# Reading the samples' keys and values as f32 in the attention stage, without bf16 copies made earlier in device memory

**Profile.** How to read it: one execution, slowest core, us unless ns; L and a number is a source line. 1 busy time by engine, 2 the same in 40 slices (tenths; PEclk the granted TensorE clock), 3 DMA queues, 4 the chain that set the end, 5 groups by cost and what they waited for, 6 DMA issues and landing times.

```text
span 2198.8 us, 35776 instructions; the slowest of 8 cores (2167.5 to 2198.8 us)
## 1 busy us (share of the span) xinstructions
PE 1848.6 (84%) x12738; PEld 1137.4 (52%) x12748; DVE 1042.8 (47%) x2168; ACT 608.0 (28%) x1283; POOL 344.6 (16%) x428
## 2 busy tenths in 40 slices
PE   6991735166999799878979997999999999999994
PEld 2450323034666566655646664666666666666562
DVE  6941358871223900643885435344344333333487
ACT  2120125042112511541453330230131132033244
POOL 2021335000233100112320000000000000000332
PEclk9995877587999999879989998999999999999997
DMA  9639999999777952997035444343442443534613
GB/s 166 106 46 119 122 130 112 114 111 247 129 129 130 168 96 70 313 290 123 6 53 77 67 59 67 58 79 50 86 75 51 72 74 68 87 64 87 114 63 102
DMA packets 64380, 229.67 MB, mean 104 GB/s; under 512 B 6672, under 2 KB 17808, under 8 KB 59472
## 3 DMA queue, kind: packets, MB, share of 16 engines
q0 software_dynamic: 49312, 199.20, 55.8%
q1 hardware_dynamic: 14896, 28.19, 4.3%
HBM read 377.36 MB, written 49.05 MB: 194 GB/s over the span
## 4 chain that ended last, share of the span: by engine, by line
PE 66%; DVE 12%; DMA 10%; issue 6%; another core or an unknown queue 3%; ACT 2%; DVEq 0%; POOL 0%; ACTq 0%; POOLq 0%; SPq 0%
PE psb L838 29%; PE psb L700 14%; PE psb L854 8%; PE psb L525 5%; DVE RT L1165 4%; PE psb L873 3%; DVE TS L1165 2%; DMA wbt<-w_o 2%; DMA ws<-w_glu 2%; DMA WIP<-w_in_p 1%; PE psb L719 1%; PE psb L554 1%; DVE LNT L1165 1%; DMA XPRE<-xp 1%
## 5 line engine op out<-in xcount | busy, mean ns | idle before, releaser
L838 PE MATMUL psb<-AT,ws 128*128 128x364 bf16 (+1 forms) x4128 | 645.4, 318 | 2.0 <-DVE UE L1567 2.0
L838 PEld LDWEIGHTS psb<-AT,ws 128*128 128x128 bf16 x4128 | 402.7, 98 | 244.3 <-issue 3.8
L854 PE MATMUL psb<-ACTG,ws 128*128 128x364 bf16 (+1 forms) x1344 | 218.4, 323 | 19.3 <-DVE RT L1165 10.7
L1165 DVE TENSOR_TENSOR RT<-RT,psb 128x364 f32<-128x364 f32 (+1 forms) x288 | 140.9, 527 | 192.0 <-PE psb L854 121.0
L854 PEld LDWEIGHTS psb<-ACTG,ws 128*128 128x128 bf16 x1344 | 132.6, 99 | 104.5 <-issue 27.6
L700 PE MATMUL psb<-AT,ws 128*128 128x364 bf16 (+1 forms) x1056 | 170.5, 324 | 9.6 <-DMA ws<-w_o 8.7
L1567 DVE CAST UE<-psb 128x364 bf16<-128x364 f32 x88 | 43.1, 531 | 249.6 <-PE psb L838 249.6
L1547 DVE SCALAR_TENSOR_TENSOR CA<-GE,CW,CA 128x128 f32<-128x128 f32 (+3 forms) x264 | 135.9, 570 | 52.9 <-ACT CA L1143 48.0
L1635 POOL TENSOR_TENSOR LNT<-LNT,RT 128x364 f32<-128x364 f32 (+2 forms) x98 | 123.2, 1257 | 187.9 <-DVE RT L1165 147.3
L700 PEld LDWEIGHTS psb<-AT,ws 128*128 128x128 bf16 x1056 | 104.6, 99 | 75.0 <-issue 15.1
L1165 DVE TENSOR_TENSOR RT<-RT,LNT 128x364 f32<-128x364 f32 (+2 forms) x224 | 142.7, 705 | 0.7
(11 more groups left out here) (255 smaller groups left out, 2442.1 us busy)
## 6 DMA issues: line engine op xcount, KB each, us to landing
ws<-w_gate POOLq DMA_DIRECT2D x22, 1024.0 KB, 9.5
ws<-w_up POOLq DMA_DIRECT2D x22, 1024.0 KB, 9.5
kTb<-kTs POOLq DMA_DIRECT2D x16, 1024.0 KB, 46.9
vb<-vs POOLq DMA_DIRECT2D x16, 1024.0 KB, 46.5
ws<-w_down POOLq DMA_DIRECT2D x32, 512.0 KB, 6.5
ws<-kTb POOLq DMA_DIRECT2D x10, 1024.0 KB, 13.7
ws<-vb POOLq DMA_DIRECT2D x10, 1024.0 KB, 11.5
RT<-xr SPq DMA_DIRECT2D x4, 2180.0 KB, 31.3
```

The source lines that it names most:

```text
L838: ins = pe.matmul(out=bank(t)[:, 0:c1 - c0], lhsT=W[:, kc, (f % 2) * 128:(f % 2) * 128 + 128], rhs=AT[:, kc, c0:c1], start=(kc == 0), stop ...
L854: ins = pe.matmul(out=bank(t)[:, 0:c1 - c0], lhsT=W[:, fl, (mo % 2) * 128:(mo % 2) * 128 + 128], rhs=ACTG[gi % 2][:, fl, c0:c1], start=(fl ...
L1165: tt = lambda out, a, b, op: dve.tensor_tensor(out=out, in0=a, in1=b, op=op)
```

**Timings so far.**

| what | value |
|---|---|
| time, median of 3 runs | 2194.87 us (2188.8 to 2210.02) |
| profiled execution: time / span of its slowest core | 2200.62 / 2198.8 us |
| casting copies, device memory to device memory | 32 of 1024 KB (as bf16), issued 146.0 to 359.6 us, median 46.9 (keys) and 46.5 us (values) to landing |
| loads of the bf16 copies | 32 of 1024 KB, issued 821.1 to 962.4 us, three of them before 880 us |
| loads of w_o | 8 of 1024 KB (as bf16) |
| 170 to 220 us | PE busy 1.91 us, DMA share 1.00, 113 GB/s |
| 360 to 430 us | PE busy 9.15 us, DVE 58.96 us, DMA share 1.01, 109 GB/s |
| 518 to 705 us | PE busy 181.19 us, DMA share 0.82, 145 GB/s |
| 1400 to 1800 us | PE busy 395.82 us, DMA share 0.42, 72 GB/s |

**Task.**

```python
def cross_attn(h, k, v, w_q, w_o):
    q = (h @ w_q).reshape(nb, t, N_XHEADS, XHEAD_DIM)
    s = jnp.einsum('bthd,bmhd->bhtm', q, k).astype(jnp.float32) * (XHEAD_DIM ** -0.5)
    p = jax.nn.softmax(s, axis=-1).astype(v.dtype)
    o = jnp.einsum('bhtm,bmhd->bthd', p, v).reshape(nb, t, N_XHEADS * XHEAD_DIM)
    return o @ w_o
...
def layer(x, mk, mv, ...):
    u = x @ w_in
    a_out, new_pool = pool_mixer(u[..., :D_POOL], ...)
    b_out, new_re, new_im = ssm_mixer(u[..., D_POOL:], ...)
    mix = jnp.concatenate([a_out, b_out], axis=-1) @ w_out
    h = layer_norm(ALPHA * x + mix, ln1_g, ln1_b)
    h = layer_norm(ALPHA * h + cross_attn(h, mk, mv, w_q, w_o), ln2_g, ln2_b)
    f, new_conv = conv_ffn(h, conv_buf, w_gate, w_up, conv_w, conv_b, w_down)
    y = layer_norm(ALPHA * h + f, ln3_g, ln3_b)
...
# prompt: keys and values computed from mem_prompt; samples: taken from cache_mem_k, cache_mem_v
# D_MODEL 2048, 4 heads of 512, 256 memory tokens, D_FF 5632; everything float32
```

**Patch.** The two scratch arrays and all 32 casting copies are gone, and so is the wait for them. The attention stage loads the f32 inputs into the same buffers, in the same order, cast to bf16 on the way.

```diff
-    kTb = nc.dram_tensor("kTb", [16, 128, KC, NMEM], BF16, kind="Internal").ap()
-    vb = nc.dram_tensor("vb", [16, 128, 2, D], BF16, kind="Internal").ap()
...
-        def kv_cast(n):
-            for k in range(kv_done[0], kv_done[0] + n):
-                out, src = ((kTb, kTs), (vb, vs))[k % 2]
-                pool.dma_start(out=out[k // 2], in_=src[k // 2], max_dma_last_dim=8192).then_inc(*sig.dma("kv_cast", k))
-            kv_done[0] += n
...
         load(("ip", 0), w_in_p[0])
         load(("ip", 1), w_in_p[1])
-        kv_cast(6)
...
         for m in range(8):
             if 2 < m + 2 < 8:
                 load(("ip", m + 2), w_in_p[m + 2])
-            kv_cast(1)
...
-            if g2 % 4 == 2:
-                kv_cast(1)
...
-        kv_cast(10)
...
-        pool.wait_ge(*sig.total("kv_cast"))
         for q in range(16):
-            load(("sk", q), kTb[q])
-            load(("sv", q), vb[q])
+            load(("sk", q), kTs[q])
+            load(("sv", q), vs[q])
```

More of the change, by code:

```diff
@@ L1637, in x_load @@
             pool.dma_start(out=out, in_=src, max_dma_last_dim=8192).then_inc(*sig.dma(name, 0))
-        def kv_cast(n):
-            for k in range(kv_done[0], kv_done[0] + n):
-                out, src = ((kTb, kTs), (vb, vs))[k % 2]
-                pool.dma_start(out=out[k // 2], in_=src[k // 2], max_dma_last_dim=8192).then_inc(*sig.dma("kv_cast", k))
-            kv_done[0] += n
-        kv_done = [0]
         x_load(XPRE[0], xp[0], "xp0")
```

**After the run.** The edit cost 0.73% of the run time.

The changed kernel took 2205.82 us (median of 20 runs) where the kernel before took 2194.88 us (20 runs): a ratio of 1.0073, 95% interval 1.0039 to 1.0106. It is about 16 us slower by the ratio. The time lies within the range that was given, 2135 to 2222 us, but the kernel was forecast to get faster by 18 us and got slower.

What follows compares the result with a forecast made beforehand. The prediction took DMA to set the pace in mixers and attention: about 98 us back in the mixers and 80 us lost in the attention sum to about -18 us, or 2177 us, range 2135 to 2222 us.

Steps and rivals of the forecast that it cites:

- 98 us given back early: Mixers, without the copies: pooling stage 70 us, h0 15 us and GLU 13 us come back, about 98 us in all.
- 80 us lost in the attention: Attention: loads reading twice the bytes end near 1107 us instead of near 1025 us, a loss of about 80 us.
- both places are bound by DMA: Mixers and attention: DMA sets the pace in both; the change moves DMA work from the former to the latter.
- I give the pooling stage back 70 us: Pooling mixer: weights land within several microseconds of issue, PE's 68.1 us wait for them goes, and 70 us come back.
- The 15 us for h0: After the pooling mixer: of 20.32 us in the chain for the sample states h0, 15 us come back.
- The GLU 13 us: GLU: PE's single 13.4 us wait for its weights goes without the copies, giving 13 us back.
- That loses about 80 us: Attention: 37 loads issued after 880 us, at 6.1 us each, end near 1107 us instead of near 1025 us.
- 6.1 us per load: Attention: a load of 1 MB goes from about 3.1 to 6.1 us, from 345 against 171 GB/s written.
- its way to the other side: Whole kernel: casting loads run slower, losing 110 us, and VectorE holds the mixers to 75 us back: 2230 us.
- the 110 us: Attention: the loss if casting loads run at 145 GB/s with 0.82 share or worse.

**Why the prediction was wrong.**

The main cause of the outcome: the change takes the casting copies off the DMA engines early and doubles the bytes that the samples' loads read in the attention, both places wait for DMA, and the attention loses a little more than the mixers gain. With the copies left out and the attention still loading bf16 blocks, the kernel took 2110.93 us against 2186.58 us, 3.41% less; with the copies kept and the attention loading f32, 2274.61 us, 4.03% more. The sum, +0.62%, is the measured +0.73% within its interval.

The forecast set 98 us given back early against 80 us lost in the attention. The step that failed is the first of these above all: it took waits seen on one core as time to be had in full. The mean core (the mean over the eight cores) came to the first score of the attention 82.5 us earlier between the two profiled executions, and 74.0 us earlier when the run with the copies kept and f32 loads is set beside the changed kernel. The second was too small: from the first score to the first gate matmul, which opens the feed-forward part, 91.4 us were lost.

- **That both places are bound by DMA was right**, and so was that the early gain lasts until the attention: the mean core comes to its first score 82.5 us earlier and to its first gate matmul 8.9 us later.
- **"I give the pooling stage back 70 us" was too much; it gave back about 60.** The end of VectorE's pooled sums went from 304.7 to 244.1 us on the mean core, 60.6 us. The step took the waits of PE (TensorE) for the pooling weights, 68.1 us, as time to be had in full. PE itself did get it: its last pooling matmul starts at 222.4 us instead of 290.0, 67.6 us earlier, since a block of weights lands in 6.8 us instead of 28.2. But VectorE, which sums what PE delivers, had caught up while PE waited (from 140 to 320 us it waited for PE's results for 78.6 us on the core profiled before and for 18.1 us on the one profiled after), and now is behind: it needs 21.7 us after PE's last pooling matmul where it needed 14.7. The chain of work that ended last in the changed kernel, core 1, goes through these sums (start, us, what), and VectorE is busy for 24.58 of the 25 us from 220 to 245 us:
```profile
219.08 1.79 DVE E L1616
...
226.40 1.54 DVE PT L1255 x3
228.33 3.23 DVE PT L1255 x3
...
235.23 2.10 DVE E L1616
...
242.55 1.64 DVE PT L1255 x3
```
- **The 15 us for h0, the sample states, nearly held.** From the end of the pooling mixer to the first arithmetic on them it was 20.3 us before (core 6) and 5.2 us after (core 1, 245.2 to 250.39 us); on the mean core it was 19.2 and 5.6 us, a gain of 13.6.
- **"The GLU 13 us" was one core's number in one execution.** PE's wait for the GLU weights was 15.9 us in all, 13.4 of it at once, on the core profiled before, 6.9 us on core 0 of the same execution, and on cores 1 and 3 the trace shows none. From the second state-space part to the GLU the mean core went from 143.8 to 137.9 us, 6 us less; with the copies kept and only the loads changed it took 138.4 us.
- **"That loses about 80 us" was 91 us.** The mechanism was right: DMA stayed full, and the time follows the bytes read. With f32 loads of half blocks the kernel took 3.38% less than the kernel before, and the attention's 360.5 us fell to 269.0 (cores 0 to 3). The size was off: 6.1 us per load came from a single 10 us stretch at 171 GB/s. From the first score, at 791.4 us, to the landing of the last weights w_o, at 1027.2 us, the 37 loads took 235.8 us, 6.4 us each, with 163 GB/s written from 800 to 850 us. The kernel before took 144.2 us for the same steps on the core profiled there (880.8 to 1025.0), so the loss there is 91.6 us.

Between the two profiled executions the early gain fell short of the forecast by 15.5 us (98 against 82.5) and the loss was 11.4 us larger: 27 us, from 18 us faster to 8.9 us slower at the first gate matmul. The rest of the way to the measured 16 us slower fits the lateness of the profiled kernel before: it came to its first score at 873.1 us, and the run with the copies kept and f32 loads, the same program up to there, at 864.6 us. With one execution of each this is not shown. The forecast was a small difference of two large terms, and all errors above leaned the same way, towards a faster kernel. The prediction had named one of them as its way to the other side, that VectorE holds the mixers so that only 75 us come back; the 110 us that it set beside this for the attention did not come.

In the attention the kernel before reads 345 GB/s with bf16 loads, and the changed one twice 168 to 172, about 340, with f32 loads. The Trainium skill, HBM Reference, section "Specifications (TRN2)", gives each core about 358 GB/s when both cores that share a memory domain stream. The traces agree: both rates lie 4 to 6% below it. No run here tells a limit of the memory from one of the DMA engines that reads equally fast.

**What to carry to other kernels.**

Price a casting load by the bytes that it reads, and both ends of a move of traffic by the stage where it lands: a stage whose DMA engines are already full pays for every byte, and a stage that waits for small loads gives back only as much as its next limit allows. When the forecast is a small difference of two large terms, take each term as the mean over the cores, and over more than one execution where waits vary, and check what paces the stage once the wait is gone. Undoing each half by itself shows both terms at full size, and here they add up.

**What the runs showed of the hardware.**

A load that reads 1 MB as f32 and writes 0.5 MB as bf16 took no less time than one that reads and writes 1 MB of bf16: the stage lasted 269.0 and 268.7 us, and the DMA engines, full in both, wrote 169 and 341 GB/s, which is 3.1 us per load in each. So the cast during the load, and half as many bytes written, made no difference that these runs show.

A load of 512 KB of weights took 28.2 us from issue to landing (median of 8) in the kernel that issues casting copies between these loads, and 6.8 us without the copies.
